# Sample tokens and the last 512 prompt tokens in two groups of 264 columns

### What is the reference?

```python
def token_mixers(h, ctx_a, ctx_b, w_in, b_in, w_dw_a, b_dw_a, ln_conv_g, ln_conv_b, w_dw_b, w_o, b_o):
    z = h @ w_in + b_in                                    # (B, T, D_IN)
    a_val, a_gate, g_b, g_c, b_val = jnp.split(
        z, [D_A, 2 * D_A, 2 * D_A + D_B, 2 * D_A + 2 * D_B], axis=-1)
    u = a_val * jax.nn.sigmoid(a_gate)
    ua, new_ctx_a = causal_depthwise(ctx_a, u, w_dw_a)
    ua = jax.nn.silu(layer_norm(ua + b_dw_a, ln_conv_g, ln_conv_b))
    v = g_c * b_val
    vb, new_ctx_b = causal_depthwise(ctx_b, v, w_dw_b)
    ub = g_b * vb
    out = jnp.concatenate([ua, ub], axis=-1) @ w_o + b_o   # shared output projection
    return out, new_ctx_a, new_ctx_b

def trunk_layer(x, ...):
    x = layer_norm(ALPHA * x + 0.5 * swiglu(x, f1_wg, f1_wu, f1_wd), ln_f1_g, ln_f1_b)
    m, new_a, new_b = token_mixers(x, ctx_a, ctx_b, ...)
    x = layer_norm(ALPHA * x + m, ln_mix_g, ln_mix_b)
    x = layer_norm(ALPHA * x + 0.5 * swiglu(x, f2_wg, f2_wu, f2_wd), ln_f2_g, ln_f2_b)
```

### What was edited?

For b = 1 and p = 1 the groups (512 prompt tokens, 16 samples) become two groups of 264 columns: the first holds prompt tokens 0 to 263 of the half, the second holds 264 to 511 and the 16 samples, which follow them in `xT`. A list of pieces says which columns of a bank go where. The ScalarE eviction takes a group as a whole, the VectorE eviction takes each piece by itself (264; 248 and 16). The tokens that order the engines (`V`, `U`, `catB`) are kept by halves at column 264. All other groups stay at 512.

```diff
--- before.py
+++ after.py
@@ -678,7 +678,13 @@
             out = []
 
             def gs(p):
-                return [((2 * b + p) * 512, 512)] + ([(2048, NS)] if b == 1 and p == 1 else [])
+                tok0 = (2 * b + p) * 512
+                if b == 1 and p == 1:
+                    return [(tok0, 264, ((0, 264, 0),)), (tok0 + 264, 264, ((0, 248, 264), (248, NS, None)))]
+                return [(tok0, 512, ((0, 512, 0),))]
+
+            def halves(name, o, m, p=None):
+                return [(name, h) if p is None else (name, p, h) for h in range(2) if (o < 264 if h == 0 else o + m > 264)]
 
             def ME(p):
                 return ["RM5", "RM6"][p]
@@ -696,19 +702,21 @@
                 s1, s2 = sl
                 P.op("dve", lambda e: e.tensor_copy(out=V[:, 0:2], in_=haloV[:, ch, :]),
                      reads=[("haloV", ch)] + MC, writes=["Vh"])
-                for (tok0, n) in gs(p):
+                for (tok0, n, pieces) in gs(p):
                     b1, b2, q = cb5(), cb5(), sgmr()
                     proj(s1, tok0, n, b1)
                     proj(s2, tok0, n, b2)
                     P.op("act", lambda e, n=n, b1=b1, q=q: e.activation(
                         out=sgm[:, q, :n], in_=bank(b1, n), func=AF.Identity, bias=cc(C_BIN + 12 + ch)),
                         reads=pst(b1) + ["cst"] + MC, writes=[("sgm", q)])
-                    dst, wt = (V[:, 2:514], "V") if n == 512 else (VSb[:, ch, :], ("VS", ch))
-                    P.op("dve", lambda e, n=n, b2=b2, q=q, dst=dst: e.scalar_tensor_tensor(
-                        out=dst, in0=bank(b2, n), scalar=cc(C_BIN + 16 + ch), in1=sgm[:, q, :n], op0=ALU.add, op1=ALU.mult),
-                        reads=pst(b2) + [("sgm", q), "cst"] + MC, writes=[wt])
+                    for (lo, m, o) in pieces:
+                        dst, wt = (VSb[:, ch, :], [("VS", ch)]) if o is None else (V[:, 2 + o:2 + o + m], halves("V", o, m))
+                        P.op("dve", lambda e, lo=lo, m=m, b2=b2, q=q, dst=dst: e.scalar_tensor_tensor(
+                            out=dst, in0=ps[:, b2 * 512 + lo:b2 * 512 + lo + m], scalar=cc(C_BIN + 16 + ch),
+                            in1=sgm[:, q, lo:lo + m], op0=ALU.add, op1=ALU.mult),
+                            reads=pst(b2) + [("sgm", q), "cst"] + MC, writes=wt)
                 wb = C_WB + ch * KB
-                rv = ["V", "Vh", "cst"] + MC
+                rv = [("V", 0), ("V", 1), "Vh", "cst"] + MC
                 P.op("dve", lambda e: e.tensor_scalar(out=accB[:, :], in0=V[:, 0:512], scalar1=cc(wb),
                                                       scalar2=None, op0=ALU.mult), reads=rv, writes=["accB"])
                 for j in (1, 2):
@@ -716,7 +724,7 @@
                         out=accB[:, :], in0=V[:, j:j + 512], scalar=cc(wb + j), in1=accB[:, :],
                         op0=ALU.mult, op1=ALU.add), reads=rv + ["accB"], writes=["accB"])
                 P.op("dve", lambda e: e.tensor_copy(out=haloV[:, ch, :], in_=V[:, 512:514]),
-                     reads=["V"] + MC, writes=[("haloV", ch)])
+                     reads=[("V", 1)] + MC, writes=[("haloV", ch)])
                 if has_s(p):
                     cb3 = CB[:, ch, :].rearrange("p (s j) -> p s j", j=2)
                     P.op("dve", lambda e: e.tensor_scalar(out=accBS[:, ch, :], in0=cb3[:, :, 0], scalar1=cc(wb), scalar2=None,
@@ -743,19 +751,21 @@
                     P.op("dve", lambda e, n=n, q=q: e.tensor_scalar(out=sgm[:, q, :n], in0=sgm[:, q, :n], scalar1=0.5,
                                                                     scalar2=0.5, op0=ALU.mult, op1=ALU.add),
                          reads=[("sgm", q)] + MC, writes=[("sgm", q)])
-                    dst, wt = (U[:, p, 30:542], ("U", p)) if n == 512 else (USb[:, ch, :], ("US", ch))
-                    P.op("dve", lambda e, n=n, b2=b2, q=q, dst=dst: e.scalar_tensor_tensor(
-                        out=dst, in0=bank(b2, n), scalar=cc(C_BIN + ch), in1=sgm[:, q, :n], op0=ALU.add, op1=ALU.mult),
-                        reads=pst(b2) + [("sgm", q), "cst"] + MC, writes=[wt])
-                    if has_s(p) and n == 512:
-                        P.op("dve", lambda e, b2=b2, q=q: e.scalar_tensor_tensor(
-                            out=lastU[:, ch, :], in0=ps[:, b2 * 512 + 482:b2 * 512 + 512], scalar=cc(C_BIN + ch),
-                            in1=sgm[:, q, 482:512], op0=ALU.add, op1=ALU.mult),
-                            reads=pst(b2) + [("sgm", q), "cst"] + MC, writes=[("lastU", ch)])
+                    for (lo, m, o) in pieces:
+                        dst, wt = (USb[:, ch, :], [("US", ch)]) if o is None else (U[:, p, 30 + o:30 + o + m], halves("U", o, m, p))
+                        P.op("dve", lambda e, lo=lo, m=m, b2=b2, q=q, dst=dst: e.scalar_tensor_tensor(
+                            out=dst, in0=ps[:, b2 * 512 + lo:b2 * 512 + lo + m], scalar=cc(C_BIN + ch),
+                            in1=sgm[:, q, lo:lo + m], op0=ALU.add, op1=ALU.mult),
+                            reads=pst(b2) + [("sgm", q), "cst"] + MC, writes=wt)
+                        if has_s(p) and o == 264:
+                            P.op("dve", lambda e, b2=b2, q=q: e.scalar_tensor_tensor(
+                                out=lastU[:, ch, :], in0=ps[:, b2 * 512 + 218:b2 * 512 + 248], scalar=cc(C_BIN + ch),
+                                in1=sgm[:, q, 218:248], op0=ALU.add, op1=ALU.mult),
+                                reads=pst(b2) + [("sgm", q), "cst"] + MC, writes=[("lastU", ch)])
                 P.op("dve", lambda e: e.tensor_copy(out=haloU[:, ch, :], in_=U[:, p, 512:542]),
-                     reads=[("U", p)] + MC, writes=[("haloU", ch)])
+                     reads=[("U", p, 1)] + MC, writes=[("haloU", ch)])
                 P.op("sp", lambda e: e.dma_start(out=uscr[p], in_=U[:, p, :]),
-                     reads=[("U", p), ("Uh", p), ("Uz", p)] + MC, writes=[("uscr", p)], dma="us_%d" % p)
+                     reads=[("U", p, 0), ("U", p, 1), ("Uh", p), ("Uz", p)] + MC, writes=[("uscr", p)], dma="us_%d" % p)
 
             def rep_in(ch, p):
                 src = uscr[p].rearrange("(g c) t -> c g t", g=4)
@@ -764,18 +774,20 @@
                          reads=[("uscr", p)] + MC, writes=[("R2", p, s_)], dma="r2_%d_%d" % (p, s_))
 
             def tG(ch, p, s1):
-                for (tok0, n) in gs(p):
+                for (tok0, n, pieces) in gs(p):
                     bk = cb5()
                     proj(s1, tok0, n, bk)
-                    if n == 512:
-                        dst, wt = catB[:, p, ch, :], [("catB", p, ch)]
-                        a, rt = accB[:, :], ["accB", "RM7"] + MC
-                    else:
-                        dst, wt = catS[:, 4 + ch, :], [("catS", 4 + ch)]
-                        a, rt = accBS[:, ch, :], [("accBS", ch)] + MC
-                    P.op("dve", lambda e, n=n, bk=bk, dst=dst, a=a: e.scalar_tensor_tensor(
-                        out=dst, in0=bank(bk, n), scalar=cc(C_BIN + 8 + ch), in1=a, op0=ALU.add, op1=ALU.mult),
-                        reads=pst(bk) + ["cst"] + rt, writes=wt)
+                    for (lo, m, o) in pieces:
+                        if o is not None:
+                            dst, wt = catB[:, p, ch, o:o + m], halves("catB", o, m, (p, ch))
+                            a, rt = accB[:, o:o + m], ["accB", "RM7"] + MC
+                        else:
+                            dst, wt = catS[:, 4 + ch, :], [("catS", 4 + ch)]
+                            a, rt = accBS[:, ch, :], [("accBS", ch)] + MC
+                        P.op("dve", lambda e, lo=lo, m=m, bk=bk, dst=dst, a=a: e.scalar_tensor_tensor(
+                            out=dst, in0=ps[:, bk * 512 + lo:bk * 512 + lo + m], scalar=cc(C_BIN + 8 + ch), in1=a,
+                            op0=ALU.add, op1=ALU.mult),
+                            reads=pst(bk) + ["cst"] + rt, writes=wt)
 
             def tD0(ch):
                 wcol = C_WP + ch * 32
@@ -943,7 +955,7 @@
                                            rhs=wo[:, k, h * 512:(h + 1) * 512], start=(k == 4), stop=(k == 3))
                     return ins
                 rt = [("catS", k) for k in range(8)] if t == 16 else \
-                    [("catA", k, t % 4) for k in range(4)] + [("catB", par, k) for k in range(4)]
+                    [("catA", k, t % 4) for k in range(4)] + [("catB", (par, k), h) for k in range(4) for h in range(2)]
                 P.op("pe", peq if t == 16 else pe, reads=rt + [("wo", q) for q in range(4)] + (["RM7"] + WR if t < 16 else []), writes=pst(4, 2))
 
             def at(i, d, prompt=False):
```

### What does the profiler show before the change?

One profiled execution on the slowest core, in us unless ns is written; L12 is line 12 of the kernel. 1 busy time (PEld: TensorE's weight loads), 2 busy tenths in 40 slices (PEclk: granted clock), 3 DMA queues, 4 the chain that ended last, 5 costly groups with the idle time before them and its releaser, 6 DMA issues.

```text
span 1213.0 us, 19792 instructions; the slowest of 8 cores (1209.9 to 1213.0 us)
## 1 busy us (share of the span) xinstructions
PE 1190.2 (98%) x7131; PEld 632.4 (52%) x7230; DVE 540.5 (45%) x895; ACT 241.5 (20%) x429; POOL 197.2 (16%) x308
## 2 busy tenths in 40 slices
PE   7999999999999999999999999999999999999997
PEld 3544444455555566555444444445444466666444
DVE  1223216663433455727854434455736532222356
ACT  1111110121122245321021121235330011111000
POOL 1111112310101012322210100113412110000111
PEclk8999999999999999999999999999999999999999
DMA  9797877776655538995346656438994244543032
GB/s 193 113 189 125 140 145 151 149 155 119 113 106 103 126 62 174 198 214 151 105 111 108 119 99 128 99 85 170 196 185 152 99 104 76 85 71 88 21 109 104
DMA packets 64368, 152.80 MB, mean 126 GB/s; under 512 B 7760, under 2 KB 24464, under 8 KB 64000
## 3 DMA queue, kind: packets, MB, share of 16 engines
q0 software_dynamic: 34592, 79.21, 42.8%
q1 hardware_dynamic: 29680, 72.32, 18.7%
HBM read 202.79 MB, written 28.70 MB: 191 GB/s over the span
## 4 chain that ended last, share of the span: by engine, by line
PE 96%; DMA 2%; issue 1%; DVE 0%; POOL 0%; ACT 0%; DVEq 0%; ACTq 0%; POOLq 0%
PE ps L538 50%; PE ps L602 24%; PE ps L690 12%; PE ps L942 5%; PE ps L794 2%; DMA sb_xT<-xta 2%; PE ps L413 1%; PE ps L620 1%; PE ps L911 1%; PE ps L880 1%; PE ps L608 0%; DVEq L166 0%; ACT sb_mv L498 0%; POOL sb_xT L1096 0%; PE ps L934 0%
## 5 line engine op out<-in xcount | busy, mean ns | idle before, releaser
L538 PE MATMUL ps<-sb_xT,sb_ring 128*128 128x352 bf16 (+3 forms) x3544 | 630.9, 336 | 8.9 <-DVE sb_dummy L341 3.3
L538 PEld LDWEIGHTS ps<-sb_xT,sb_ring 128*128 128x128 bf16 x3584 | 349.0, 98 | 272.5 <-issue 13.4
L545 DVE TENSOR_TENSOR sb_hT<-sb_sg,ps 128x352 bf16<-128x352 f32 (+3 forms) x224 | 128.8, 576 | 407.8 <-PE ps L538 389.7
L602 PE MATMUL ps<-sb_RW,sb_hT 128*128 128x512 bf16 x1335 | 293.4, 379 | 1.8 <-issue 0.5
L602 PEld LDWEIGHTS ps<-sb_RW,sb_hT 128*128 128x128 bf16 x1364 | 132.8, 98 | 158.1 <-issue 0.2
L543 ACT ACTIVATE sb_sg<-ps 128x352 f32<-128x352 f32 (+3 forms) x224 | 113.6, 507 | 486.2 <-PE ps L538 437.3
L690 PE MATMUL ps<-sb_xT,sb_wring 128*128 128x512 bf16 (+1 forms) x780 | 145.2, 336 | 1.2 <-issue 0.2
L351 POOL DMA_DIRECT2D sb_ring<-wgu x87 | 48.0, 552 | 471.3 <-PE ps L538 412.6
L690 PEld LDWEIGHTS ps<-sb_xT,sb_wring 128*128 128x128 bf16 x800 | 67.8, 97 | 74.7 <-issue 0.8
L443 POOL TENSOR_SCALAR sb_mv<-sb_mv 128x1 f32<-128x1 f32 (+1 forms) x50 | 44.5, 891 | 351.1 <-DVE sb_mv L441 351.1
L435 DVE SCALAR_TENSOR_TENSOR sb_xr<-sb_xr,ps 128x1024 f32<-128x1024 f32 x47 | 57.3, 1219 | 97.8 <-PE ps L602 77.5
(11 more groups left out here) (93 smaller groups left out, 486.1 us busy)
## 6 DMA issues: line engine op xcount, KB each, us to landing
sb_ring<-wgu POOLq DMA_DIRECT2D x87, 512.0 KB, 7.2
sb_RW<-wd POOLq DMA_DIRECT2D x33, 512.0 KB, 13.4
sb_wring<-win POOLq DMA_DIRECT2D x40, 256.0 KB, 5.9
sb_RW<-uscr SPq DMA_DIRECT2D x64, 135.0 KB, 6.1
sb_xr<-xp SPq DMA_DIRECT2D x16, 512.0 KB, 9.1
x1s<-sb_xr SPq DMA_DIRECT2D x16, 512.0 KB, 4.0
sb_xr<-x1s SPq DMA_DIRECT2D x16, 512.0 KB, 10.3
x2s<-sb_xr SPq DMA_DIRECT2D x16, 512.0 KB, 8.9
```

Of the source, the lines that this page charges most:

```text
L538: ins = e.matmul(bank(bk, n), lhsT=ring[:, s, c:c + 128], rhs=xT[:, k, tok0:tok0 + n], start=(k == 0), stop=(k == KC - 1))
L545: P.op("dve", lambda e: e.tensor_tensor(out=hT[:, f, l0:l0 + n], in0=sg[:, q, :n], in1=bank(bu, n), op=ALU.mult), reads=[("sg", q)] + pst( ...
L602: ins = e.matmul(ps[:n, (yb + h) * 512:(yb + h + 1) * 512], lhsT=hT[:, f, l0:l0 + n], rhs=wd[:, f, h * 512:(h + 1) * 512], start=(f == 0), ...
```

### How long did it take before?

| what | value |
|---|---|
| time, median of 3 | 1214.66 us (1214.13 to 1214.91) |
| time of the profiled execution | not recorded; of it the profile has the span |
| its span, slowest core | 1213.0 us (cores from 1209.9) |
| TensorE busy | 1190.2 us, 98% of the span |
| VectorE / ScalarE / GpSimd busy | 45% / 20% / 16% |
| chain that ended last | TensorE 96%; line 538 (up-projection) 50%, line 602 (down-projection) 24%, line 690 (mixer's input projections) 12% |
| granted TensorE clock, mean of a core | 0.995 to 0.998 |

### What happened to the run time?

The kernel needs nearly the same time, 0.19% less.

| | before | after |
|---|---|---|
| time, median of 16 runs each | 1214.99 us (1214.13 to 1215.85) | 1212.76 us (1211.51 to 1213.28) |
| ratio of the times | | 0.9981, 95% interval 0.9974 to 0.9989 |
| time and span of the profiled execution | span 1213.0 us | time 1211.51 us, span 1210.0 us (cores from 1207.6) |
| VectorE busy | 540.5 us | 543.1 us |
| granted TensorE clock, mean of a core | 0.995 to 0.998 | 0.995 to 0.998 |

The kernel is 2.2 us, 0.19%, faster. A ratio is computed with its interval and is not simply the quotient of the two medians.

What follows compares the result with a forecast made beforehand. TensorE, busy for 98% of the span, was taken to set the end; 4 to 24 ns less for each of 160 pairs saves likeliest 2.4 us, with nothing added by VectorE, giving 1212.3 us, range 1210.2 to 1214.9.

Steps and rivals of the forecast that it cites:

- the likeliest saving: Input projections of the last prompt half: 4 to 24 ns less per pair, times 160: 0.6 to 3.8 us, likeliest 2.4.
- What sets the end: Whole kernel: TensorE, busy for 98% of the span, carries 96% of the chain that ended last, 12 points on input projections.
- The sizes of the terms: Input projections, per matmul: 36 ns at 16 columns, 212 to 222 at 512, 117 to 122 at 264.
- The pair of before: Last prompt half, one weight tile: matmuls of 512 and 16 columns together cost 248 to 258 ns.
- the pair of after: Last prompt half, one weight tile: two matmuls of 264 columns together cost 234 to 244 ns.
- Bound by its weight load.: Input projections: a 16-column matmul adds 36 ns against 7 ns of columns, bound by a load that long matmuls hide.
- VectorE: Evictions off the path: one more piece costs about 0.2 us, some 2.5 us over 12 evictions, none at the end.
- The other side: 264-column surcharge like 336's or more, late second half delaying U's store: pairs 5 to 10 ns dearer, 1216 us; slower 0.08.

### Why was the prediction right?

The forecast was 1212.3 us, likeliest because 160 pairs of matmuls (the two that share a weight tile) would each get some 15 ns shorter. Measured were 1212.76 us and some 16 ns for a pair. The mechanism was right; that the likeliest saving came so close to the measured one is in part luck, since both pairs were priced too high by about as much. Point by point:

- **What sets the end.** The prediction took TensorE's issue of matmuls in the second mixer as the only thing that counts. That held: the stage between the first up-projection ahead of that mixer and its output projection went from 184.40 to 181.67 us, with six of eight cores at exactly 181.67, and behind it all cores took 416.3 to 416.4 us before and 416.3 after.
- **The main cause.** The gain comes from taking 160 short matmuls off a floor in their price. A 16-column matmul behind its own 128x128 weight load takes 25.5 ns from start to start, although its columns take 7 ns. Two groups of 264 have no matmul below that floor: 2 x 112.5 = 225.0 ns for a weight tile in place of 215.9 + 25.5 = 241.4 ns, times 160 is 2.6 us. Three other kernels bear it out. With 464 and 64 columns the stage took the same 181.67 us; with 496 and 32, where the short one is still on the floor, it took 183.17 us, 1.2 us less than before; and with 512 and a sample group padded to 56 columns it took 184.50 us, 0.1 us more than before, so 40 extra columns were nearly free. With the matmuls left at 512 and 16 columns and only the evictions cut as in the change it took 184.23 us, so the matmuls themselves bring 2.56 us, 16.0 ns for each of the 160 pairs. The Trainium skill, "TensorE: Matmul & The Clock Gate", section "Back-to-back issue gap", gives a spacing of N/2.4 + 2.5 ns and a floor of about 25 ns for 1 to 64 columns. An estimate from these figures gives 160 x 16 ns for the change, and the traces agree with both (112.5 ns at 264 columns, 25.5 at 16 and 32, 26.0 at 56), but for the end of the floor: at 64 columns the distance is 29.1 ns, on the line and not on the floor. The same section calls the formula one for isolated matmuls and puts a sustained stream of 512 columns at about 131 ns each; here a sustained stream takes 215.9 ns, and the measurement decides.
- **The sizes of the terms.** The prediction had the short matmul at 36 ns, the long one at 212 to 222, and 264 columns at 117 to 122. They are 25.5, 215.9 and 112.5. They came from busy time over count, which counts the tail of the last matmul of each stretch in full (a short matmul is on record for 170 ns), and the 212 ns from a stretch of 32 matmuls less eight short ones at that 36 ns. The pair of before was set 7 to 17 ns too high and the pair of after 9 to 19 ns too high, so the difference came out right though neither sum did. The surcharge over pure columns is 2.6 ns at every width from 128 columns up, not 7 to 13.
- **"Bound by its weight load."** This is what the prediction gave as the reason for the short matmul's price. It was argued, not shown, and is not settled. With the samples' weight loads cut to 64 columns the short matmuls came 31 to 32 ns apart rather than 25, and the kernel got 2.6 us slower (one execution of each, 1218.18 against 1215.62 us). But their matmuls were narrowed with the loads, so this shows that the form matters and not that the load alone does; whether the full load or the issue makes the 25 ns is open.
- **VectorE.** 2.5 us more work over 12 chunk evictions was forecast, none of it at the end. Its busy time rose by 2.6 us (540.5 to 543.1). With the evictions cut alone and the matmuls left at 512 and 16 columns the kernel took 1215.41 us against 1215.54 us. The stage even became 0.17 us shorter, through one pause of VectorE behind the mixer that shrank from 0.27 to 0.11 us; that is the small rest of the 2.72 us, and the prediction didn't have it.
- **The other side.** The prediction's strongest doubt was a surcharge on 264 columns as high as the 13 ns that it read at 336, and a late store of `U`, for which the depthwise matmuls would wait. There is no such surcharge (142.5 ns at 336 columns are 2.5 above the columns), and after the change TensorE of the slowest core never waits for longer than 0.1 us between 606 and 830 us.

### What carries over to other kernels?

A matmul of few columns with its own weight load costs about 25 ns here at 16 as at 32 columns, so a handful of odd rows (samples, a remainder) should ride with a neighbouring group in such a way that no group is narrower than some 56 columns; of the two cuts measured beyond that, 264 and 264 or 464 and 64 columns, neither is better. The price is a few more evictions, 0.2 us each, which cost nothing here because VectorE waits for TensorE. The gain can be read ahead from the starts of the matmuls: what a short one takes, less its columns at 2.4 GHz and the 2.6 ns that every matmul pays, times their number. Read such prices from start to start, not from busy time over count, and when a change is worth a few tenths of a per cent lay the two traces over each other by an instruction that both have in the same number, since the stage repeats to 0.01 us on most cores where whole runs scatter by 1 us and more. Take the median of the cores: single ones were off by 0.1 to 1.1 us.

### What did the runs show of the hardware that was not expected?

- The price of a matmul is very even: 215.9, 195.8, 149.2, 112.5, 55.9 and 29.1 ns at 512, 464, 352, 264, 128 and 64 columns are all within 0.2 ns of columns/2.4 + 2.6, though each has a weight load recorded at 98 ns. Two cores whose whole spans differ by 3.1 us (1213.0 and 1209.9) run the mixer's stage in 184.40 and 184.39 us.
- A weight load of 64 columns with its matmul of 64 output rows is not cheaper than one of 128 but dearer: mostly 31 to 32 ns against 25 between short matmuls, some 93 ns more on going from full loads to such loads (309 against 216 ns) and some 83 ns more on going back (108 against 25). The step from a full load to the 32-column loads of the depthwise matmuls costs the same 93 ns (309) in every kernel here. The Trainium skill, "TensorE: Matmul & The Clock Gate", section "Weight-path perf modes — Fast Weight Load (FWL) and DoubleRow", says that the fast load needs all 128 weight columns. The trace fits that.
- VectorE paused 0.27 us between two dependent one-column operations in the kernel before and 0.11 us once other instructions ahead of them had been cut differently. TensorE waited 0.17 us less for what follows, on every core; the reason for the pause is not known.
